# The low halves of the weights: subtracted on VectorE, or on GpSimd

## The chip, the cores and the metric

The kernel runs on one core of a Trainium2 chip, as one program with an instruction stream of its own for each engine: TensorE (PE in the profile), VectorE (DVE), ScalarE (ACT), GpSimd (POOL) and SyncE (SP). The engines meet at semaphores only. The metric is the device time of one execution in microseconds, as the median of three.

## The reference

A trunk of four layers on 512 tokens of width 1024, all in float32. Each layer has a token mixer (a 31-tap depthwise convolution in layers 0 and 3, a gated unit in layer 1, a 3-tap convolution in layer 2), a SwiGLU network of inner width 2816, and an embedding that is added through a gate. Cut to what matters here:

```python
for i in range(4):
    x = layer_norm(ALPHA * x + mixer(x), ln1_g[i], ln1_b[i])
    x = layer_norm(ALPHA * x + (silu(x @ w_gate[i]) * (x @ w_up[i])) @ w_down[i], ln2_g[i], ln2_b[i])
    x = x + sigmoid(x @ ple_w_gate[i]) * rms_norm(p[i] @ ple_w_proj[i], ple_norm_g[i])

def mixer_conformer_conv(x, ...):       # layers 0 and 3
    a, g = split(x @ w_pw1 + b_pw1)
    h = causal_depthwise_conv(a * sigmoid(g), w_dw) + b_dw     # 31 taps
    return silu(layer_norm(h, ln_g, ln_b)) @ w_pw2
```

## The kernel before

Every product in near-float32 precision is made of three matmuls in a shorter format. A number is split into a high part (rounded by a copy) and a low part (number minus high part), and a product is low*high + high*low + high*high. Activations are held transposed, channels on the partitions, in tiles of 128 x 512.

**Weight units.** All weights pass through a ring of `RING` = 4 slots. A unit is 256 rows by 512 columns of a weight, 128 x 1024 in a slot, and there are 432 of them. SyncE loads unit u into `raw` once `lo_ready` has counted unit u - 4. ScalarE makes `w_hi` from it (`split`, L854), when PE has finished unit u - 4 (`pe_done`). VectorE makes `w_lo` = `raw` - `w_hi` (`weight_lo`, L1164) and counts `lo_ready` up. PE waits for that count before it touches the unit (`lo_of_unit`), then runs 24 matmuls of 512 columns.

**Stages.** `plan()` lists them: `conv_in` (4 groups of 4 units, layers 0 and 3), `sgu_v`, `sgu_u`, `short_in`, `short_gate`, `mixer_out`, `ffn_in`, `ffn_out`, `ple_proj`, `ple_gate`. A group fills four PSUM banks; groups alternate between two sets of four.

**Order by hand.** Each engine's queue is in the order in which the code is written. VectorE has much else to do, so its weight subtractions are dealt out among the other work: `lo_to(end)` makes those up to unit `end`, `lo_more(n)` the next n. In `conv_in`, `convolve` puts one in after every third tap. In the loop of `ffn_in` four stand ahead of each group's own work.

**conv_in.** PE does 16 units, and then, by matmuls with diagonal matrices, 20 taps for each of four of the eight channel tiles (L813, 80 matmuls). VectorE does the other four tiles with all 31 taps and the last 11 taps of PE's four (L1452, L1456, one instruction a tap and tile). The sum over the first four tiles (`norm_centre_sum`, L1182 and L1184) goes to PE for a mean (`centre`, L630), which stands after the third of PE's four tiles. At the end VectorE adds PE's tiles (`norm_last`, L1213, L1208), and PE makes the statistics (`stats`, from L639) before the next stage can start. `gated_input` (L1464) makes the convolution's input from a group's PSUM banks and so frees them; PE's `take_half` waits for that two groups later.

**mixer_out and the second half of ffn_out.** There are eight such ends, two a layer. The 512 tokens are done in two halves of 256, so that VectorE and ScalarE normalise one half (`last_finish`: `half_evict`, `half_sums_of`, `half_root`, `half_scale`, `half_lo_pair`) while PE works on the other. PE's statistics matmuls L660 and L663 wait for the sums of VectorE (L1301 and L1308). Four `lo_more()` stand in `last_finish`, and further ones ahead of it.

**sgu_v** is the first stage of layer 1; L1547 frees a group's banks there, after the weight subtractions of the group ahead.

**GpSimd** fills three constants at the start and does nothing after them.

## Time and profile before

| | |
|---|---|
| Median of 3 runs | 2779.41 us (2775.84 to 2779.77) |
| The profiled execution's own time | 2779.41 us |
| Its span, first to last instruction | 2777.6 us |
| PE busy | 2633.5 us, 95% of the span |
| DVE busy | 1495.4 us, 54% |
| ACT busy | 944.1 us, 34% |
| POOL busy | 0.8 us |
| Weight subtractions on DVE | 432, 526.7 us |

The span is that of one profiled execution. Busy time is that of instructions which compute. A wait names the instruction that released it, and the line is that of the waiting and of the releasing instruction. The chain is followed from the last instruction back to what released each step, so that its shares say where time is spent one thing after the other. On a timeline "x6" is six like instructions in a row, with the time from the first one's start to the last one's end.

### The profile page before, as it was taken

To read this page: it belongs to the slowest core of one execution; us is meant where nothing else is said; L and a number is where in the kernel's file an instruction comes from. 1 tells how busy PE (TensorE), PEld (TensorE's weight loads), DVE (VectorE), ACT (ScalarE), POOL (GpSimd) and SP (SyncE) were. 2 spreads that over 40 slices of the span, in tenths; PEclk is the share of its full clock that TensorE was granted. 3 is DMA by queue.
4 is the path that set the end of the run, shared out by engine and by line. 5 is a ranking of instruction groups with operands and counts; after the bars stand their busy time and mean duration, and the time that the engine had idled before them with its cause. 6 is when DMAs were issued, how large, how long until landed. Compare 5 with 4: busy or idle time off the path is not lost.

```text
span 2777.6 us, 32955 instructions
## 1 busy us (share of the span) xinstructions
PE 2633.5 (95%) x13341; PEld 2212.5 (80%) x13341; DVE 1495.4 (54%) x1755; ACT 944.1 (34%) x1274; POOL 0.8 (0%) x7
## 2 busy tenths in 40 slices
PE   6978999999899899999999999999999978999998
PEld 5637888898788788888988888888988548888897
DVE  4998433266552664333664473332667987333365
ACT  3415422234323243222252243222254235222234
POOL 0000000000000000000000000000000000000000
PEclk9999999999999999999999999999999989999999
DMA  4202332222313123333223323233222102333221
GB/s 135 84 0 61 91 96 94 98 95 80 121 63 119 54 70 99 98 96 101 92 69 106 99 69 105 92 98 106 92 75 85 53 8 84 94 96 98 99 84 54
DMA packets 188020, 236.94 MB, mean 85 GB/s; under 512 B 14284, under 2 KB 132868, under 8 KB 187780
## 3 DMA queue, kind: packets, MB, share of 16 engines
q1 hardware_dynamic: 187908, 235.36, 26.4%
q8 instruction: 81, 1.33, 0.2%
q14 instruction: 31, 0.25, 0.0%
HBM read 233.21 MB, written 2.10 MB: 85 GB/s over the span
## 4 chain that ended last, share of the span: by engine, by line
PE 76%; DVE 18%; ACT 4%; issue 1%; SPq 0%; DMA 0%; DVEq 0%; ACTq 0%
PE psum L590 13%; PE psum L591 13%; PE psum L592 13%; PE psum L675 13%; DVE h_f L1456 7%; PE psum L605 5%; PE psum L604 5%; PE psum L603 5%; PE psum L580 2%; PE psum L581 2%; PE psum L586 2%; DVE w_lo L1164 2%; ACT a_hi L932 1%; ACT xf L937 1%; DVE rstd L1324 1%
## 5 line engine op out<-in xcount | busy, mean ns | idle before, releaser
L1164 DVE TENSOR_TENSOR w_lo<-raw,w_hi 128x1024 fp32r<-128x1024 f32 x432 | 526.7, 1223 | 980.2 <-ACT w_hi L854 979.3
L854 ACT CAST w_hi<-raw 128x1024 fp32r<-128x1024 f32 x432 | 451.8, 1050 | 1196.1 <-PE psum L592 660.3
L590 PE MATMUL psum<-a_hi,w_lo 128*128 128x512 f32 x1056 | 410.9, 389 | 0.0
L592 PE MATMUL psum<-a_hi,w_hi 128*128 128x512 f32 x1056 | 410.8, 389 | 0.0
L591 PE MATMUL psum<-a_lo,w_hi 128*128 128x512 f32 x960 | 373.5, 389 | 0.0
L675 PE MATMUL psum<-h_hi,w_hi 128*128 128x256 f32 x1072 | 245.7, 289 | 4.6 <-DVE h_hi L1338 4.3
L590 PE MATMUL psum<-h_hi,w_lo 128*128 128x512 f32 x632 | 246.2, 390 | 0.0
L592 PE MATMUL psum<-h_hi,w_hi 128*128 128x512 f32 x632 | 245.9, 389 | 0.0
L591 PE MATMUL psum<-h_lo,w_hi 128*128 128x512 f32 x632 | 245.9, 389 | 0.0
L592 PEld LDWEIGHTS psum<-a_hi,w_hi 128*128 128x128 f32 x1056 | 198.2, 188 | 41.1
L590 PEld LDWEIGHTS psum<-a_hi,w_lo 128*128 128x128 f32 x1056 | 198.2, 188 | 41.1
L1456 DVE SCALAR_TENSOR_TENSOR h_f<-h_f,prm 128x512 f32<-128x512 f32 x336 | 226.1, 745 | 0.2
L675 PE MATMUL psum<-a_hi,w_lo 128*128 128x256 f32 x704 | 196.2, 303 | 15.6 <-ACT a_hi L932 15.6
L591 PEld LDWEIGHTS psum<-a_lo,w_hi 128*128 128x128 f32 x960 | 180.2, 188 | 37.3
L675 PEld LDWEIGHTS psum<-h_hi,w_hi 128*128 128x128 f32 x1072 | 192.2, 197 | 7.5 <-DVE h_hi L1338 6.2
L675 PE MATMUL psum<-h_hi,w_lo 128*128 128x256 f32 x768 | 196.9, 286 | 0.0
L675 PE MATMUL psum<-a_hi,w_hi 128*128 128x256 f32 x704 | 191.7, 296 | 0.0
L605 PE MATMUL psum<-a_hi,w_hi 128*128 128x512 f32 x440 | 171.2, 389 | 0.0
L603 PE MATMUL psum<-a_hi,w_lo 128*128 128x512 f32 x440 | 171.2, 389 | 0.0
L675 PEld LDWEIGHTS psum<-a_hi,w_lo 128*128 128x128 f32 x704 | 145.4, 207 | 18.1 <-ACT a_hi L932 17.3
L675 PE MATMUL psum<-h_lo,w_hi 128*128 128x256 f32 x848 | 152.6, 283 | 0.0
L675 PEld LDWEIGHTS psum<-h_hi,w_lo 128*128 128x128 f32 x768 | 147.3, 192 | 1.3 <-issue 1.0
(231 smaller groups left out, 3884.6 us busy)
## 6 DMA issues: line engine op xcount, KB each, us to landing
raw<-in_ffn_w_gate_dram SPq DMA_DIRECT2D x176, 256.0 KB, 2.8
raw<-in_ffn_w_up_dram SPq DMA_DIRECT2D x176, 256.0 KB, 3.0
raw<-in_ffn_w_down_dram SPq DMA_DIRECT2D x176, 256.0 KB, 3.0
raw<-in_a_w_pw_dram SPq DMA_DIRECT2D x96, 256.0 KB, 3.1
raw<-in_ple_w_gate_dram SPq DMA_DIRECT2D x64, 256.0 KB, 3.0
raw<-in_b_w_in_dram SPq DMA_DIRECT2D x64, 256.0 KB, 3.0
raw<-in_c_w_in_dram SPq DMA_DIRECT2D x48, 256.0 KB, 2.9
raw<-in_b_w_out_dram SPq DMA_DIRECT2D x32, 256.0 KB, 3.0
```

Source lines behind the costliest of these rows:

```text
L580: pe.matmul(bank(grp.g, j), st, mv, start=(k == 0), stop=False)
L581: pe.matmul(bank(grp.g, j), st_hi, mv_hi, start=False, stop=False)
L590: pe.matmul(bank(grp.g, j), st_lo, mv_hi, start=(k == 0), stop=False)
L591: pe.matmul(bank(grp.g, j), st_hi, mv_lo, start=False, stop=False)
L592: done = pe.matmul(bank(grp.g, j), st_hi, mv_hi, start=False, stop=False)
L603: pe.matmul(bank(grp.g, j), st_lo, mv_hi, start=(k == 0), stop=False)
L604: pe.matmul(bank(grp.g, j), st_hi, mv_lo, start=False, stop=False)
L605: done = pe.matmul(bank(grp.g, j), st_hi, mv_hi, start=False, stop=(a == UK - 1))
L675: return pe.matmul(hcol(bank(grp.g, 2 * h + j // 2), j % 2), w, hcol(mv, h), start=start, stop=stop, skip_group_check=True)
L854: act.copy(hi_u[r], raw_u[r]).then_inc(hi_ready, 1)
L1164: dve.tensor_tensor(lo_u[u % RING], raw_u[u % RING], hi_u[u % RING].bitcast(F32), ALU.subtract)\
L1456: own.add(dve.scalar_tensor_tensor(y, x, w, y, ALU.mult, ALU.add))
```

## The change

The 432 weight subtractions leave VectorE's queue and stand in a loop on GpSimd, 108 times four, in the same order of units, each behind a wait for `hi_ready`. `lo_ready` is counted up by GpSimd. `weight_lo`, `lo_to`, `lo_more` and all calls of them go, and `lo_of_unit` is written out where it was used (SyncE, PE), with the same counts. Three other things move in VectorE's and PE's order:

- In `conv_in`, the input of the fourth group (`gated_input(s, s.groups[3])`) stood between taps 13 and 14 of channel tiles 2 and 3. It now stands behind the centre sum.
- PE's `centre` stands after the second of its four tiles and not after the third.
- In `mixer_out` the first half's `half_evict` and `half_sums_of` stand ahead of `half_first_sums(s, 1)` in all layers. That was so before too, save in layer 1.

```diff
@@ sync @@
-                    sp.wait_ge(*lo_of_unit(wait))
+                    sp.wait_ge(lo_ready, wait)
...
@@ gpsimd @@
+            with pool.Fori(0, totals["unit"] // RING) as it:
+                for r in range(RING):
+                    pool.wait_ge(hi_ready, it * RING + (r + 1))
+                    pool.tensor_tensor(lo_u[r], raw_u[r], hi_u[r].bitcast(F32), ALU.subtract)\
+                        .then_inc(lo_ready, 1)
...
@@ tensor @@
-                    pe.wait_ge(*lo_of_unit(grp.unit + ku))
+                    pe.wait_ge(lo_ready, grp.unit + ku + 1)
...
-                        if i == 2:
+                        if i == 1:
                             centre(s)
...
@@ vector @@
-            def weight_lo(u, passed=0):
-
-                dve.wait_ge(hi_ready, passed + u + 1)
-                dve.tensor_tensor(lo_u[u % RING], raw_u[u % RING], hi_u[u % RING].bitcast(F32), ALU.subtract)\
-                   .then_inc(lo_ready, 1)
...
             def last_finish(s, grp):
-                half_evict(s, grp, 0)
-                half_sums_of(s, 0)
-                if s.kind == "mixer_out" and grp.units == SKEW:
-                    half_first_sums(s, 1)
-                lo_more()
                 half_root(s, 0)
                 half_scale(s, 0, 0)
-                lo_more()
                 half_scale(s, 0, 1)
                 half_lo_pair(s, 0, 0)
                 half_scale(s, 0, 2)
                 half_lo_pair(s, 0, 1)
-                lo_more()
                 half_evict(s, grp, 1)
                 half_lo_pair(s, 0, 2)
-                lo_more()
                 half_sums_of(s, 1)
...
             def mixer_out(s):
                 first, last = s.groups
-                lo_to(last.unit + LEAD - 1)
                 last_enter(s, first)
-                lo_to(last.unit + LEAD)
                 half_centre(s, 0)
                 half_first_sums(s, 0)
                 half_centre(s, 1)
-                if last.units > SKEW:
-                    half_first_sums(s, 1)
-                lo_to(last.unit + last.units)
+                half_evict(s, last, 0)
+                half_sums_of(s, 0)
+                half_first_sums(s, 1)
                 last_finish(s, last)
...
                 for k in range(first, end):
-                    if k > first and (k - first) % 3 == 0:
-                        lo_to(min(lo_end[0] + 1, lo_end_at))
...
                     if grp.index == 2:
                         gated_input(s, s.groups[2])
-                        convolve(s, 2, *w, 4, 14, TAPS_A, "a_b_dw", fresh=False, lo_end_at=ahead)
-                        gated_input(s, s.groups[3])
-                        convolve(s, 2, *w, 14, TAPS_A, TAPS_A, "a_b_dw", fresh=False)
+                        convolve(s, 2, *w, 4, TAPS_A, TAPS_A, "a_b_dw", fresh=False)
                         norm_centre_sum(y)
                     if grp.index == 3:
+                        gated_input(s, s.groups[3])
                         own.settle()
...
                     for grp in s.groups[1:3]:
-                        for ku in range(grp.units):
-                            weight_lo(grp.unit + grp.units + ku, it * (2 * grp.units))
                         ffn_in_epilogue(grp, it * (2 * (grp.units - 1 + TILES)) + grp.mark,
...
```

What the engines' queues hold follows, at the places that matter. The first piece is VectorE in the first `conv_in`, from the first gated input on; `w_lo` are the weight subtractions, `h_f_58` the convolution's input and sums. Before:

```order
L1464 SCALAR_TENSOR_TENSOR h_f_58<-psum,prm,tmp 128x512 x2
L1452 TENSOR_SCALAR h_f_58<-h_f_58,prm 128x512 x2
L1456 SCALAR_TENSOR_TENSOR h_f_58<-h_f_58,prm 128x512 x4
L1164 TENSOR_TENSOR w_lo<-raw,w_hi 128x1024
L1456 SCALAR_TENSOR_TENSOR h_f_58<-h_f_58,prm 128x512 x6
L1164 TENSOR_TENSOR w_lo<-raw,w_hi 128x1024
```

The same place now, up to the centre sum `ysum`:

```order
L1431 SCALAR_TENSOR_TENSOR h_f_58<-psum,prm,tmp 128x512 x2
L1419 TENSOR_SCALAR h_f_58<-h_f_58,prm 128x512 x2
L1423 SCALAR_TENSOR_TENSOR h_f_58<-h_f_58,prm 128x512 x34
L1431 SCALAR_TENSOR_TENSOR h_f_58<-psum,prm,tmp 128x512 x2
L1423 SCALAR_TENSOR_TENSOR h_f_58<-h_f_58,prm 128x512 x26
L1419 TENSOR_SCALAR h_f_58<-h_f_58,prm 128x512 x2
L1423 SCALAR_TENSOR_TENSOR h_f_58<-h_f_58,prm 128x512 x6
L1431 SCALAR_TENSOR_TENSOR h_f_58<-psum,prm,tmp 128x512 x2
L1423 SCALAR_TENSOR_TENSOR h_f_58<-h_f_58,prm 128x512 x54
L1168 TENSOR_TENSOR tmp<-h_f_58 128x1024
L1170 TENSOR_TENSOR ysum<-tmp 128x512
L1431 SCALAR_TENSOR_TENSOR h_f_58<-psum,prm,tmp 128x512 x2
```

The taps now follow each other without a break, and the fourth gated input is behind `ysum`. The next piece is VectorE in `last_finish` of the first `mixer_out`, from the second pair's subtraction (`a_lo`) to the sums of the second half. Before:

```order
L1338 TENSOR_TENSOR a_lo<-xf,a_hi 128x2x256
L1164 TENSOR_TENSOR w_lo<-raw,w_hi 128x1024
L1291 TENSOR_TENSOR xf<-psum,xf 128x2x256 x2
L1338 TENSOR_TENSOR a_lo<-xf,a_hi 128x2x256
L1164 TENSOR_TENSOR w_lo<-raw,w_hi 128x1024
L1301 TENSOR_TENSOR tmp<-tmp,xf 128x256 x4
```

Now:

```order
L1324 TENSOR_TENSOR a_lo<-xf,a_hi 128x2x256
L1277 TENSOR_TENSOR xf<-psum,xf 128x2x256 x2
L1324 TENSOR_TENSOR a_lo<-xf,a_hi 128x2x256
L1287 TENSOR_TENSOR tmp<-tmp,xf 128x256 x4
```

Two weight subtractions are gone from between these steps. GpSimd's queue, whose loop of four runs 108 times, is now, behind its constants:

```order
L529 TENSOR_TENSOR w_lo<-raw,w_hi 128x1024
L528 REGISTER_ALU
L529 TENSOR_TENSOR w_lo<-raw,w_hi 128x1024
L528 REGISTER_ALU
L529 TENSOR_TENSOR w_lo<-raw,w_hi 128x1024
L528 REGISTER_ALU
L529 TENSOR_TENSOR w_lo<-raw,w_hi 128x1024
```

Nothing else stands in that queue, so each subtraction follows its `w_hi` directly.

## Rows read from the trace of the kernel before

**Rows 1.** Page of the profile, the span and section 1
```profile
span 2777.6 us, 32955 instructions
...
PE 2633.5 (95%) x13341; PEld 2212.5 (80%) x13341; DVE 1495.4 (54%) x1755; ACT 944.1 (34%) x1274; POOL 0.8 (0%) x7
```

**Rows 2.** Page, section 4, the chain that ended last, by line
```profile
PE psum L590 13%; PE psum L591 13%; PE psum L592 13%; PE psum L675 13%; DVE h_f L1456 7%; PE psum L605 5%; PE psum L604 5%; PE psum L603 5%; PE psum L580 2%; PE psum L581 2%; PE psum L586 2%; DVE w_lo L1164 2%; ACT a_hi L932 1%; ACT xf L937 1%; DVE rstd L1324 1%
```

**Rows 3.** Waits of PE: us in total, times, longest us
```profile
PE psum L639 <- DVE tmp L1208: 27.9, 2, 14.0
PE psum L660 <- DVE tmp L1301: 18.5, 8, 2.3
PE psum L675 <- ACT a_hi L932: 15.6, 8, 2.4
PE psum L580 <- DVE w_lo L1164: 13.1, 1, 13.1
```

**Rows 4.** Groups of DVE, shapes apart: busy us, mean ns, idle before
```profile
L1164 DVE TENSOR_TENSOR w_lo<-raw,w_hi 128x1024 fp32r<-128x1024 f32 x432 | 526.7, 1223 | 980.2 <-ACT w_hi L854 979.3
...
L1456 DVE SCALAR_TENSOR_TENSOR h_f<-h_f,prm 128x512 f32<-128x512 f32 x336 | 226.1, 745 | 0.2
...
L1413 DVE TENSOR_TENSOR a_f<-a_f 128x2048 f32<-128x2048 f32 x4 | 9.1, 2284 | 0.0
...
L1597 DVE TENSOR_SCALAR a_f<-a_f,small 128x2048 f32<-128x2048 f32 x4 | 5.1, 1342 | 0.0
```

**Rows 5.** DVE in order of time: start us, us, what it is
```profile
62.70 1.23 DVE L1164 TENSOR_TENSOR w_lo<-raw,w_hi 128x1024 fp32r<-128x1024 f32 x1 [1.69 <-ACT w_hi L854]
63.84 4.06 DVE L1456 SCALAR_TENSOR_TENSOR h_f<-h_f,prm 128x512 f32<-128x512 f32 x6
67.81 1.22 DVE L1164 TENSOR_TENSOR w_lo<-raw,w_hi 128x1024 fp32r<-128x1024 f32 x1
...
160.55 1.00 DVE L1452 TENSOR_SCALAR h_f<-h_f,prm 128x512 f32<-128x512 f32 x2
...
200.92 0.68 DVE L1213 TENSOR_TENSOR h_f<-psum,h_f 128x512 f32<-128x512 f32 x1
```

**Rows 6.** Groups of DVE in the stretch 57 to 160 us
```profile
L1164 DVE TENSOR_TENSOR w_lo<-raw,w_hi 128x1024 fp32r<-128x1024 f32 x12 | 14.6, 1218 | 1.7 <-ACT w_hi L854 1.7
```

**Rows 7.** PE in order of time, end of the first conv_in stage
```profile
170.31 0.79 PE L630 MATMUL psum<-ysum,ones_r 128*128 128x512 f32 x1
...
184.68 3.60 PE L813 MATMUL psum<-h_f 128*128 128x512 f32 x8
202.25 2.07 PE L639 MATMUL psum<-tmp,ones 128*128 128x512 f32 x2 [13.98 <-DVE tmp L1208]
```

**Rows 8.** DVE in order of time, ffn_out of layer 0
```profile
655.93 1.22 DVE L1164 TENSOR_TENSOR w_lo<-raw,w_hi 128x1024 fp32r<-128x1024 f32 x1
...
658.87 1.22 DVE L1164 TENSOR_TENSOR w_lo<-raw,w_hi 128x1024 fp32r<-128x1024 f32 x1
```

**Rows 9.** DVE in order of time, mixer_out of layer 0
```profile
242.63 1.22 DVE L1164 TENSOR_TENSOR w_lo<-raw,w_hi 128x1024 fp32r<-128x1024 f32 x1
...
257.31 1.22 DVE L1164 TENSOR_TENSOR w_lo<-raw,w_hi 128x1024 fp32r<-128x1024 f32 x1
```

**Rows 10.** DVE in order of time, sgu_v of layer 1
```profile
731.37 1.23 DVE L1164 TENSOR_TENSOR w_lo<-raw,w_hi 128x1024 fp32r<-128x1024 f32 x1 [4.22 <-ACT w_hi L854]
```

**Rows 11.** ACT in order of time, start of the program
```profile
21.18 4.25 ACT L873 CAST h_hi<-xf 128x512 fp32r<-128x512 f32 x8
```

**Rows 12.** PE in order of time, start of the program
```profile
28.04 0.77 PE L580 MATMUL psum<-h_hi,w_lo 128*128 128x512 f32 x1 [13.08 <-DVE w_lo L1164]
```

**Rows 13.** Groups of POOL, shapes apart
```profile
L525 POOL TENSOR_SCALAR_AFFINE_SELECT ident<-ident 128x128 f32<-128x128 f32 x1 | 0.3, 295 | 0.1
L522 POOL MEMSET ident<- 128x128 f32 x1 | 0.2, 205 | 0.3 <-POOLq L1674 0.3
...
L1674 POOL MEMSET const-float32-1.0<- 128x1 f32 x1 | 0.1, 99 | 0.0
```

More of the change, by code:

```diff
@@ L723, in last_group @@
                 for ku in range(whole, grp.units - 1):
-                    pe.wait_ge(*lo_of_unit(grp.unit + ku))
+                    pe.wait_ge(lo_ready, grp.unit + ku + 1)
                     half_by_k(s, grp, ku, 0)
@@ L727, in last_group @@
                         centre_half(s, ku)
-                pe.wait_ge(*lo_of_unit(grp.unit + grp.units - 1))
+                pe.wait_ge(lo_ready, grp.unit + grp.units)
                 half_by_tile(s, grp, grp.units - 1, 0, half_done)
@@ L739, in first_group @@
                 for ku in range(grp.units):
-                    pe.wait_ge(*lo_of_unit(grp.unit + ku))
+                    pe.wait_ge(lo_ready, grp.unit + ku + 1)
                     half_by_k(s, grp, ku, 0, normed, (lambda: stats_half(normed, 1)) if ku == 2 else None)
@@ L756, in embed, with group @@
                     last.then_inc(pt_done, 1)
-            def group(s, grp, passed=0):
+            def group(s, grp, u0):
                 for ku in range(grp.units):
-                    landed, count = lo_of_unit(grp.unit + ku)
-                    pe.wait_ge(landed, passed + count)
+                    pe.wait_ge(lo_ready, u0 + (ku + 1))
                     if s.kind == "ffn_out" and grp.index == 0:
@@ L781, in _ @@
                         continue
-                    group(s, grp)
+                    group(s, grp, grp.unit)
                     if s.kind == "sgu_v" and grp.index == 0:
@@ L804, in _ @@
                             pe.wait_ge(prod_ready, it * 2 + (s.prod0 + grp.index - 1))
-                            group(s, grp, it * per)
+                            group(s, grp, it * per + grp.unit)
                 if s.kind == "conv_in":
@@ L1157, in _ @@
             dve.wait_ge(prm_ready, 2)
-            lo_end = [0]
-            def weight_lo(u, passed=0):
-                dve.wait_ge(hi_ready, passed + u + 1)
-                dve.tensor_tensor(lo_u[u % RING], raw_u[u % RING], hi_u[u % RING].bitcast(F32), ALU.subtract)\
-                   .then_inc(lo_ready, 1)
-            def lo_to(end):
-                for u in range(lo_end[0], min(end, totals["unit"])):
-                    weight_lo(u)
-                lo_end[0] = max(end, lo_end[0])
-            def lo_more(n=1):
-                lo_to(lo_end[0] + n)
             def three(ap, n):
@@ L1377, in mixer_out @@
                 half_centre(s, 1)
-                if last.units > SKEW:
-                    half_first_sums(s, 1)
-                lo_to(last.unit + last.units)
+                half_evict(s, last, 0)
+                half_sums_of(s, 0)
+                half_first_sums(s, 1)
                 last_finish(s, last)
             def ffn_out_first(s):
-                grp = s.groups[0]
-                lo_to(grp.unit + 9)
                 embed(s, 0)
                 embed(s, 1)
-                lo_to(grp.unit + grp.units + LEAD - 1)
-                last_enter(s, grp)
-                lo_more()
+                last_enter(s, s.groups[0])
             def ple_proj(s):
-                for i in range(2):
-                    proj_out(s, i)
-                    lo_more()
+                proj_out(s, 0)
+                proj_out(s, 1)
             def ffn_out_last(s):
-                grp = s.groups[0]
                 for h in range(2):
@@ L1401, in ffn_out_last @@
                     half_first_sums(s, h)
-                lo_more()
                 rms_sum(s)
-                lo_more(3)
                 rms_scale(s)
-                lo_to(grp.unit + grp.units)
-                last_finish(s, grp)
+                half_evict(s, s.groups[0], 0)
+                half_sums_of(s, 0)
+                last_finish(s, s.groups[0])
             def rms_sum(s):
@@ L1438, in proj_out, with convolve @@
                 dve.tensor_copy(tiles(a_f32, PROJ + TILES * i, 4), bank(s.groups[i].g, 0, 4)).then_inc(proj_freed, 1)
-            def convolve(s, m0, w_name, w0, first, end, taps, bias, fresh=True, lo_end_at=0):
+            def convolve(s, m0, w_name, w0, first, end, taps, bias, fresh=True):
                 for k in range(first, end):
-                    if k > first and (k - first) % 3 == 0:
-                        lo_to(min(lo_end[0] + 1, lo_end_at))
                     for m in (m0, m0 + 1):
@@ L1507, in epilogue @@
                         own.settle()
[L1508 to L1509 removed]
+                        convolve(s, 0, *w, 0, 18, TAPS_A, "a_b_dw")
                         gated_input(s, s.groups[1])
[L1511 removed]
+                        convolve(s, 0, *w, 18, TAPS_A, TAPS_A, "a_b_dw", fresh=False)
                         own.settle()
[L1513 removed]
+                        convolve(s, 2, *w, 0, 4, TAPS_A, "a_b_dw")
                     if grp.index == 2:
                         gated_input(s, s.groups[2])
[L1516 to L1519 removed]
+                        convolve(s, 2, *w, 4, TAPS_A, TAPS_A, "a_b_dw", fresh=False)
                         norm_centre_sum(y)
                     if grp.index == 3:
+                        gated_input(s, s.groups[3])
                         own.settle()
@@ L1643, in _ @@
                     for grp in s.groups:
-                        if s.kind != "conv_in" or grp.index != 1:
-                            lo_to(grp.unit + grp.units + LEAD)
                         epilogue(s, grp)
@@ L1648, in _ @@
                 first, total = s.groups[0], len(s.groups)
-                lo_to(first.unit + first.units + LEAD)
                 ffn_in_epilogue(first, first.mark, (s.gate0 + 1, total * s.layer + 1), slice(0, 2 * SEQ))
@@ L1658, in _ @@
                                         it * 2 + (total * s.layer + grp.index))
-                lo_end[0] = s.groups[-1].unit + first.units + LEAD
 _INS = ["x", "p", "a_w_pw1", "a_b_pw1", "a_w_dw", "a_b_dw", "a_ln_g", "a_ln_b", "a_w_pw2",
```

14 lines of the change are left out of this document (4 added, 10 removed).

## The prediction

> **What bounds the kernel now.** I read the page's busy times first. PE is busy for 95% of the span and POOL for 0.8 us [rows 1], so TensorE sets the time and time can only be won or lost where it waits. The chain by line says where it does not set the end: the taps of the convolution on VectorE (L1456) hold 7% of it and the weight subtractions (L1164) 2% [rows 2]. The waits of PE price these places: 27.9 us in two waits for the sums at the end of `conv_in` (L639), 18.5 us in eight waits for the second half's sums (L660), 15.6 us behind them for ScalarE's `a_hi`, and 13.1 us once, at the start, for the first `w_lo` [rows 3]. The groups of VectorE then show what moves: 432 subtractions of 1.22 us, 526.7 us in all [rows 4]. Most cost nothing now, since they follow VectorE's idle time (980 us stand ahead of them, waiting for `w_hi`, in the same row). Those that count stand in a row of VectorE work for which PE waits.
>
> **The unknown on which the sign hangs.** Nothing in this trace shows GpSimd and VectorE at work side by side. I look at it as two questions.
>
> How long is a subtraction on GpSimd? Its own rows are small ones [rows 13]: a memset of one column takes 99 ns and of 128 columns 205 ns, so 0.83 ns a column to write; with one operand read (L525) 295 ns, so 1.54 ns a column, 0.71 more for the operand. Two operands: 0.1 + 1024 x 2.25 ns = 2.4 us, an estimate. The ends are 0.93 us (at the memset's rate), 1.7 us (at that of one operand) and 3.3 us (twice that). As throughput none of them matters: PE takes 2777.6 / 432 = 6.4 us a unit [rows 1, 4] and three further units are in the ring while one is made. GpSimd's subtractions stay hidden from PE in the long stretches, `ffn_in` above all.
>
> The Trainium skill (GPSIMD Engine Reference, § 3.1) gives 4497 ns for a two-operand add of 2048 columns, which would be about 2.25 us here, an estimate from that page; the sum by it would be 7 us lower than mine.
>
> What does it do to a VectorE instruction at the same time? Between nothing and keeping it waiting for its whole length. VectorE's own rows lean to the second: over 2048 columns a TENSOR_SCALAR, one SBUF operand, takes 1.34 us, and a TENSOR_TENSOR with two takes 2.28 us [rows 4]. Its rate hangs on operands from SBUF, so two of them leave no path unused that GpSimd could have. Nearly all that is at stake has two: the taps (L1456), the sums (L1301). I take full exclusion, in turns: GpSimd gets in behind the running VectorE instruction, and VectorE stands for 2.4 us.
>
> The Trainium skill (SBUF — State Buffer, § Who interferes with whom) says just this, that a VectorE instruction with two SBUF inputs and a GpSimd instruction that reads SBUF exclude each other and the later one waits for the whole of the first. It speaks against the change; no run here shows it yet. By it the sum is the one below, and without contact it would be rival 1's.
>
> **The sum, part by part.**
>
> *Start, -6 us.* PE's first weight matmul stands at 28.04 us, behind VectorE's eight `h_lo` and the first `w_lo` [rows 12]. ScalarE makes the first `h_hi` from 21.18 us on, eight in 4.25 us, so the first is there at 21.7, and all four `w_hi` were made ahead of it [rows 11]. GpSimd does `w_lo` from then on without VectorE. PE can start at about 21.9: 6 us earlier, and the first stage is PE's until VectorE's taps begin.
>
> *The two `conv_in` stages, +13.4 us each, +27.* From 57 us to the last sum VectorE has no pause but one of 1.7 us, and 12 subtractions stand in it [rows 6]. A subtraction takes 1.14 us of its queue (62.70 to 63.84), and six taps 3.97 us, so 0.66 each [rows 5]. Gone are 12 x 1.14 + 1.7 = 15.4 us. ScalarE and PE set when units come free, so still some 12 GpSimd subtractions fall into that stretch, each in front of a two-operand tap: 12 x 2.4 = 28.8 us. Net +13.4. VectorE reaches PE's last tile (L1213, now 200.92) at 214.3, and PE's statistics follow 1.3 us behind, as now (202.25) [rows 5, 7].
>
> Is PE later than that? Its `centre` moves ahead of the third tile: 20 taps take 17.3 us (170.94, where the L630 matmul lets the last tile begin, to 188.28), so PE comes to it at 153.0 instead of 170.31 [rows 7]. It needs `ysum`, ready now at 160.55 [rows 5], then at 172.6 (13.4 later, without the fourth gated input, two instructions at the taps' rate, 1.3 us), and the bank that this gated input frees, at 173.9. Behind the waiting `centre` stand two tiles, 34.7 us, so PE is done at 208.6, 5.7 us ahead of VectorE. PE also waits for banks in its last groups, since `gated_input` is late; that too is inside. So the moved `centre` costs nothing while VectorE is the later one, and 20 us of PE's wait only moves forward.
>
> *The eight ends of `mixer_out` and `ffn_out`, +28.* Of the subtractions there I count those that stand in VectorE's queue with PE behind them: two in each of the eight, just ahead of the second half's sums [rows 8], and two more in the three `mixer_out` of four units [rows 9]. That is 22. ScalarE makes `w_hi` in the same steps as now, so GpSimd's subtractions fall on the same steps. Each costs 2.4 instead of 1.14, so +1.26, together 27.7. The other subtractions of `last_finish` stand where VectorE waits for ScalarE, and I cost them at nothing; without that cover 16 of them would add another 20.
>
> *`sgu_v`, -2.* L1547 stands behind a subtraction of 1.23 us at 731.37, and PE behind L1547 [rows 10]. It reads PSUM and one SBUF operand, so GpSimd does not hold it up; twice 1.1 us gained.
>
> *Nothing:* the loop of `ffn_in`, where VectorE idles most of the time; the loads, whose slot is counted free 1 to 2 us later but whose cast waits longer for PE; the changed order in layer 1's `mixer_out`, where 2 us of first sums move behind the first half's, into the time in which ScalarE takes the moments.
>
> Sum: -6 + 27 + 28 - 2 = +47 us. The profiled execution took 2779.4 us itself, 1.8 over its span of 2777.6 [rows 1], and is the median of the three, so nothing is to be corrected: **2826 us**, 1.7% slower. With GpSimd at 1.7 us: conv 2 x 5.0, ends 22 x 0.56, sum +14, 2794. At 3.3 us: 2 x 24.2 and 22 x 2.16, sum +88, 2867. At 0.93 us it would be -21, 2758.
>
> **The rivals.**
>
> *1. The two engines do not touch each other: faster.* The place is VectorE's queue. The 15.4 us a `conv_in` stage go, VectorE is there at 185.5, and PE with its last tile at 188.3 becomes the later one; statistics at 189.6 instead of 202.25, -12.6 each. The ends give 22 x 1.14 = 25. Sum -6 - 25 - 25 - 2 = -58: 2721 us. It decides from the point where a GpSimd subtraction costs VectorE less than 1.14 us. For it speaks that no row shows contention; against it, the operand rates of rows 4.
>
> *2. They share, and what VectorE loses is about what it is spared.* Then conv gives only its 1.7 us pause twice and the ends nothing: -3 - 6 - 2 = -11, 2768 us.
>
> *3. VectorE's unbroken stream keeps GpSimd out.* The taps now follow each other without a break, 34 and 26 of them before the third gated input. GpSimd gets in only at breaks, and PE, with three units ahead, runs dry in `conv_in`: streams of 34 x 0.66 = 22 and 32 x 0.66 = 21 us, less the 16 us in hand (three units of 5.45, the 1.23 + 4.22 from one subtraction to the next in [rows 10]), put the end of its 16 units some 28 us later, its taps with them, from 188.3 to 216, so +15 a stage; the ends give their 25 back. Sum +30 - 25 - 8 = -3: 2776 us. The wait would then be PE's, on `w_lo` from POOL.
>
> **How the numbers follow.** Full exclusion in turns 0.66, no contact 0.20, sharing 0.07, starved GpSimd 0.07. Within 0.2% (5.6 us) of the time before is what a measurement of this kernel can hardly tell from no change. Slower is nearly all of the first case but its cheapest end, 0.65; within 0.2% the starved case, 0.07; faster the rest, 0.28. The first case by itself spans 2790 to 2867. Taking in sharing, starvation and a weak form of rival 1, the range is 2745 to 2870; what is left out is the full rival 1 and an even dearer exclusion, 2 in 10 together.
>
> **What the next profile would show.** Right: POOL busy about 432 x 2.4 = 1040 us; two-operand VectorE rows (L1423, the old L1456) with a mean well over 745 ns or with gaps between them while POOL works; PE's wait for the sums (L643, the old L639) still there, at 6 to 8 us, since `centre` (L634, the old L630) now waits some 20 us; PE's first weight matmul near 22 us. Wrong: L1423 at 745 ns and a pitch of 0.66 us beside a busy POOL (rival 1), with PE's statistics 2 us behind its last tap; PE waiting on `w_lo` with POOL as the releaser (rival 3). A GpSimd subtraction over 5 us would break the claim that it is hidden from PE.

## The result and the profile after

The changed kernel took 2841.9 us (median of 4 runs, 2841.1 to 2843.2) beside 2778.2 us for the kernel before: ratio 1.023, 95% interval 1.0212 to 1.0248, so 64 us slower. The forecast was 2826 us, 47 us slower. The result lies in the stated range of 2745 to 2870 us. The sign and the cause hold, but a term of 30 us was missing from the sum, and another was nearly twice too large.

The page after, span, section 1 and three groups (line, engine, operation; busy us, mean ns, idle before):

```profile
span 2841.2 us, 33654 instructions
...
PE 2661.6 (94%) x13341; PEld 2229.2 (78%) x13341; DVE 1155.2 (41%) x1323; ACT 945.9 (33%) x1274; POOL 1099.5 (39%) x439
...
L529 POOL TENSOR_TENSOR w_lo<-raw,w_hi 128x1024 fp32r<-128x1024 f32 x432 | 1098.6, 2548 | 1711.7 <-ACT w_hi L857 1711.4
...
L1423 DVE SCALAR_TENSOR_TENSOR h_f<-h_f,prm 128x512 f32<-128x512 f32 x336 | 270.0, 879 | 0.1
```

VectorE gave away 527 us of subtractions [rows 4] and its busy time fell by only 340 [rows 1]. Nearly all of the rest is time in which its own instructions stood still beside GpSimd's: in the run without reads, below, VectorE does the same work in 984.2 us, 171 less than here. The same 336 taps have a mean of 879 ns instead of 745 [rows 4]. A held instruction shows as a longer one, not as idle time.

PE's part: its idle time (span less busy) rose from 144.1 to 179.6 us, 35.5, and its busy time for the same 13341 matmuls by 28.1. Together that is the whole 63.6. The mean granted clock of the span is 0.975 before and 0.967 after. At full clock that would be 69 and 94 us less, an estimate that takes in the waits; so the clock explains most of the added busy time.

The waits of PE after (us in total, times, longest us):

```profile
PE psum L679 <- ACT a_hi L935: 23.7, 12, 2.9
PE psum L673 <- DVE a_f L1386: 23.0, 4, 5.7
PE psum L664 <- DVE tmp L1287: 19.4, 8, 2.6
PE psum L594 <- POOL w_lo L529: 17.2, 2, 9.3
PE psum L584 <- ACT a_hi L992: 13.0, 2, 6.5
PE psum L634 <- DVE h_f L1431: 10.1, 2, 5.1
PE psum L643 <- DVE tmp L1194: 9.4, 2, 4.8
...
PE psum L584 <- ACT h_hi L876: 6.4, 1, 6.4
```

Compared with [rows 3]: the start's wait fell from 13.1 to 6.4 us and is ScalarE's now; the statistics of `conv_in` (L643, the old L639) wait 9.4 instead of 27.9; the wait for ScalarE's `a_hi` (L679, the old L675) rose from 15.6 to 23.7; and three of the longer waits are new: for `rms_sum`'s vector sums (L673), for `w_lo` from POOL (L594), and `centre`'s (L634).

Both kernels give PE the same matmuls in nearly the same order. So each matmul's start in one trace can be set beside its start in the other, to read where the difference grows:

| place | forecast, us | measured, us |
|---|---|---|
| start | -6 | -5.6 |
| two `conv_in` stages | +27 | +8.4 and +6.6 |
| eight ends of `mixer_out` and `ffn_out` | +28 | +24.0 (four `mixer_out`), +5.7 (four `ffn_out`) |
| `sgu_v` | -2 | -6.2 |
| `rms_sum`, four times | 0 | +30.5 (8.0, 8.3, 7.2, 7.0) |
| sum | +47 | +63.4 |

**The missing term.** In the second half of `ffn_out`, ahead of `last_finish`, VectorE sums the squares of the projected embedding (L1413, L1415, L1417, after: L1382, L1384, L1386). PE's matmul over these sums, `rms_sum`, stands in the middle of its weight matmuls. In the kernel before, VectorE's queue has one `lo_more()` ahead of the sums and a `lo_more(3)` behind them. VectorE before, in layer 0, in order of time (start us, us), then PE:

```profile
602.82 1.22 DVE L1164 TENSOR_TENSOR w_lo<-raw,w_hi 128x1024 fp32r<-128x1024 f32 x1
603.96 2.28 DVE L1413 TENSOR_TENSOR a_f<-a_f 128x2048 f32<-128x2048 f32 x1
606.28 1.23 DVE L1415 TENSOR_TENSOR a_f<-a_f 128x1024 f32<-128x1024 f32 x1
607.54 0.69 DVE L1417 TENSOR_TENSOR a_f<-a_f 128x512 f32<-128x512 f32 x1
608.15 2.35 DVE L1164 TENSOR_TENSOR w_lo<-raw,w_hi 128x1024 fp32r<-128x1024 f32 x2
...
609.86 1.02 PE L669 MATMUL psum<-a_f,ones 128*128 128x512 f32 x2
```

The sums were ready at 608.23, 1.6 us before PE wanted them. After, the same place, GpSimd, VectorE, PE:

```profile
612.93 13.13 POOL L529 TENSOR_TENSOR w_lo<-raw,w_hi 128x1024 fp32r<-128x1024 f32 x4 [7.59 <-ACT w_hi L857]
...
613.65 2.51 DVE L1265 TENSOR_TENSOR tmp<-tmp 128x256 f32<-128x256 f32 x1
616.08 4.48 DVE L1382 TENSOR_TENSOR a_f<-a_f 128x2048 f32<-128x2048 f32 x1
620.60 3.26 DVE L1384 TENSOR_TENSOR a_f<-a_f 128x1024 f32<-128x1024 f32 x1
623.89 2.71 DVE L1386 TENSOR_TENSOR a_f<-a_f 128x512 f32<-128x512 f32 x1
...
626.66 2.08 PE L673 MATMUL psum<-a_f,ones 128*128 128x512 f32 x2 [5.74 <-DVE a_f L1386]
```

Four subtractions in a row, and each holds the VectorE instruction beside it by about 2.1 us: 2.51 for 0.43, 4.48 for 2.28, 3.26 for 1.23, 2.71 for 0.69. Before, one subtraction of 1.14 us of the queue stood ahead of the sums, and the other three behind them. GpSimd follows `w_hi` alone, so all four now fall beside the sums or just ahead of them. 8.3 us of holds for 1.1 make 7.2; less the 1.6 us that leaves a wait of 5.6, and the trace has 5.7. The rest of the 7.6 us a time goes with the clock. Windows of PE behind the wait in the changed kernel (window length, PE busy, the granted clock, DMA share, GB/s):

```profile
626.00:632.00 6.00, 5.34 (x19) 0.50 0.28 87
...
627.00:637.00 10.00, 10.00 (x60) 0.74 0.18 54
637.00:647.00 10.00, 10.00 (x86) 1.00 0.19 66
```

From 626 to 632 us the granted clock is 0.50, the lower of its levels of 1.2 and 2.4 GHz. Over the 10 us behind the wait it is 0.74, so 2.6 us are lost there, and it is 1.00 after them. The kernel before, with no wait here, has 1.00 from 600 to 650 us. Some of the 28 us of added busy time comes from these four places: here a wait costs PE more than it lasts.

**`conv_in`.** VectorE from 53 us on, then GpSimd:

```profile
53.26 22.61 DVE L1423 SCALAR_TENSOR_TENSOR h_f<-h_f,prm 128x512 f32<-128x512 f32 x34
75.79 1.40 DVE L1431 SCALAR_TENSOR_TENSOR h_f<-psum,prm,tmp 128x512 f32<-128x512 f32 x2
77.23 32.93 DVE L1423 SCALAR_TENSOR_TENSOR h_f<-h_f,prm 128x512 f32<-128x512 f32 x26
...
48.36 2.40 POOL L529 TENSOR_TENSOR w_lo<-raw,w_hi 128x1024 fp32r<-128x1024 f32 x1 [3.05 <-ACT w_hi L857]
...
57.73 20.34 POOL L529 TENSOR_TENSOR w_lo<-raw,w_hi 128x1024 fp32r<-128x1024 f32 x1 [6.98 <-ACT w_hi L857]
```

Two regimes stand side by side. The 34 taps run at 0.66 us each as if GpSimd were not there, and the subtraction that began at 57.73, with six taps behind the break and the seventh running, takes 20.34 us instead of 2.40. (A break is here anything that ends a run of overlapping taps, or a tap that was held.) The subtraction ends at 78.07, 2.3 us behind the start of the gated input (L1431), which reads PSUM and one operand from SBUF. Then the 26 taps take 32.93 us, 15.8 more than 26 x 0.66, since now GpSimd's subtractions go in turns with them. PE pays for the first regime with 9.3 us of wait for `w_lo`, and for the second at the end of the stage:

```profile
163.48 0.77 PE L634 MATMUL psum<-ysum,ones_r 128*128 128x512 f32 x1 [5.06 <-DVE h_f L1431]
...
196.92 3.60 PE L816 MATMUL psum<-h_f 128*128 128x512 f32 x8
205.09 1.67 PE L643 MATMUL psum<-tmp,ones 128*128 128x512 f32 x2 [4.57 <-DVE tmp L1194]
```

PE was done with its tile at 200.5, VectorE's sums came 4.6 us later. In [rows 7] PE waited 13.98 us here: its loss is no longer seen as one wait, but spread over the stage.

**`mixer_out`.** The first one loses 7.9 us. PE's wait for the second half's sums hardly grew (2.5 us at L664, before 2.3 at L660). Of the rest, 1.8 us are a new wait for `ysum` (L656, released by L1245), 3.4 are more wait for ScalarE's `a_hi`, which comes late behind held VectorE instructions (L1298 and L1318 took 2.9 and 2.8 us for 0.7), and the remainder is longer busy time.

### The profile page after: what moved, and what is told of

Its sections match the earlier page's. It is cut to its first block and busy times, and to the rows that moved or that the text cites. A ratio compares the mean times of both kernels' runs of the same rounds, so it can differ in the third digit from the quotient of the medians.

```text
span 2841.2 us, 33654 instructions
## 1 busy us (share of the span) xinstructions
PE 2661.6 (94%) x13341; PEld 2229.2 (78%) x13341; DVE 1155.2 (41%) x1323; ACT 945.9 (33%) x1274; POOL 1099.5 (39%) x439
## 5 line engine op out<-in xcount | busy, mean ns | idle before, releaser
L529 POOL TENSOR_TENSOR w_lo<-raw,w_hi 128x1024 fp32r<-128x1024 f32 x432 | 1098.6, 2548 | 1711.7 <-ACT w_hi L857 1711.4
L594 PE MATMUL psum<-a_hi,w_lo 128*128 128x512 f32 x1056 | 410.9, 389 | 0.0
L1449 DVE TENSOR_TENSOR tmp<-psum,tmp 128x1024 f32<-128x1024 f32 x40 | 49.0, 1225 | 713.5 <-ACT tmp L1006 713.5
L1423 DVE SCALAR_TENSOR_TENSOR h_f<-h_f,prm 128x512 f32<-128x512 f32 x336 | 270.0, 879 | 0.1
L594 PE MATMUL psum<-h_hi,w_lo 128*128 128x512 f32 x632 | 248.2, 393 | 17.2 <-POOL w_lo L529 17.2
L679 PE MATMUL psum<-h_hi,w_hi 128*128 128x256 f32 x1072 | 246.8, 289 | 8.8 <-DVE h_hi L1324 8.8
L594 PEld LDWEIGHTS psum<-a_hi,w_lo 128*128 128x128 f32 x1056 | 198.3, 188 | 41.1
L679 PE MATMUL psum<-a_hi,w_lo 128*128 128x256 f32 x704 | 199.9, 307 | 23.7 <-ACT a_hi L935 23.7
L679 PEld LDWEIGHTS psum<-h_hi,w_hi 128*128 128x128 f32 x1072 | 193.2, 197 | 13.6 <-DVE h_hi L1324 11.3
L679 PE MATMUL psum<-h_hi,w_lo 128*128 128x256 f32 x768 | 201.9, 292 | 0.0
L679 PE MATMUL psum<-a_hi,w_hi 128*128 128x256 f32 x704 | 194.7, 300 | 0.0
L679 PEld LDWEIGHTS psum<-a_hi,w_lo 128*128 128x128 f32 x704 | 148.2, 211 | 26.9 <-ACT a_hi L935 13.9
L679 PE MATMUL psum<-h_lo,w_hi 128*128 128x256 f32 x848 | 153.9, 285 | 0.9 <-DVE h_lo L1324 0.9
```

The costliest lines, as they stand in the source:

```text
L529: pool.tensor_tensor(lo_u[r], raw_u[r], hi_u[r].bitcast(F32), ALU.subtract)\
L594: pe.matmul(bank(grp.g, j), st_lo, mv_hi, start=(k == 0), stop=False)
L679: return pe.matmul(hcol(bank(grp.g, 2 * h + j // 2), j % 2), w, hcol(mv, h), start=start, stop=stop, skip_group_check=True)
L1423: own.add(dve.scalar_tensor_tensor(y, x, w, y, ALU.mult, ALU.add))
L1449: dve.tensor_tensor(prod, bank(grp.g, 2, 2), gate, ALU.mult).then_inc(prod_ready, 1)
```

## The experiments

**No reads by GpSimd.** In the changed kernel GpSimd writes zeros, in two memsets a unit, instead of subtracting; it waits and signals as before. What the kernel leaves out is the product with the weights' low half: it comes out as zero.

```diff
-                    pool.tensor_tensor(lo_u[r], raw_u[r], hi_u[r].bitcast(F32), ALU.subtract)
...
+                pool.memset(lo_u[u % RING].bitcast(F32)[:, 0:BANK], 0.0)
+                pool.memset(lo_u[u % RING].bitcast(F32)[:, BANK:2 * BANK], 0.0).then_inc(lo_ready, 1)
```

> The kernel after, with GpSimd filling w_lo with zeros (two memsets of 512 columns a unit, written out without the loop) instead of subtracting; the low*high third of every weight product is therefore zero. GpSimd's place, waits and signals are the same, but it reads nothing from SBUF. Exclusion theory (a GpSimd instruction that reads SBUF holds up a VectorE one with two SBUF operands): the hold goes, taps back at 745 ns mean, and the time is rival 1 of the prediction plus what the trace of after showed beyond it (start -6, conv_in -12.6 each, ends and rms sums -28, sgu_v -6): 2713 to 2725 us. Rival (delivery theory: the loss comes from w_lo reaching PE later or from the changed order): memsets are shorter, so a little faster, 2820 to 2842 us.

Measured: 2718.2 us, ratio 0.979 (0.9775 to 0.9807). Its groups, and the wait for the statistics:

```profile
L527 POOL MEMSET w_lo<- 128x512 f32 x432 | 229.7, 532 | 0.0
L526 POOL MEMSET w_lo<- 128x512 f32 x432 | 228.6, 529 | 2249.3 <-ACT w_hi L854 2249.3
L1420 DVE SCALAR_TENSOR_TENSOR h_f<-h_f,prm 128x512 f32<-128x512 f32 x336 | 224.0, 748 | 0.1
...
182.22 1.12 PE L640 MATMUL psum<-tmp,ones 128*128 128x512 f32 x2 [1.38 <-DVE tmp L1191]
```

The taps are back at 748 ns while GpSimd writes, and each `conv_in` stage is 13.9 and 13.2 us shorter than before. By this run the contact costs some 2841.9 - 2718.2 = 124 us, more than twice what the move gains without it (60). The wait at `rms_sum` is gone too, with the queues' order as in the changed kernel, so that order alone does not make it. What this run does not separate: the memsets are also shorter, 1.06 us a unit against 2.40, and PE multiplies by zeros in a third of its weight matmuls. The Trainium skill (SBUF — State Buffer, § Who interferes with whom) ties the exclusion to a GpSimd instruction that reads SBUF against a VectorE one with two SBUF inputs; the taps at 748 ns here and at 879 ns in the changed kernel agree with that.

Two instructions with one SBUF operand were held as well. VectorE scales with four `TENSOR_SCALAR` of 128x2048 in layer 1 (the old L1597), of 1.34 us each before [rows 4]; in the changed kernel two of them, beside subtractions, took 3.4 us:

```profile
L1561 DVE TENSOR_SCALAR a_f<-a_f,small 128x2048 f32<-128x2048 f32 x4 | 9.3, 2382 | 0.0
```

In the run with memsets three of the four took 1.63 us. So memsets do slow this instruction, though not the taps. Instructions that read PSUM were not held: the 40 of L1449 have a mean of 1225 ns beside subtractions, and 1217 before.

**Where it is lost: two halves of the change alone.** In the kernel before, GpSimd takes only the 12 subtractions that fall into the taps of each `conv_in` stage, from the stage's ninth unit on (first; `on_pool` names these units), or only the 160 of the `ffn_in` loops (second).

```diff
+            for u in range(totals["unit"]):
+                if on_pool(u):
...
+                    pool.tensor_tensor(lo_u[u % RING], raw_u[u % RING], hi_u[u % RING].bitcast(F32), ALU.subtract)\
+                        .then_inc(lo_ready, 1)
```

> The kernel before, with only the last 12 of the weight subtractions made during each of the two conv_in stages (units 8 to 19 counted from the stage's first) moved to GpSimd; order of everything else as before. Exclusion theory: per stage 15.4 us leave VectorE's queue and about 10.5 taps are each held up by 2.14 us (22.5 us), net +7 a stage: 2790 to 2796 us, with one GpSimd subtraction of about 20 us in the first stream of taps and a PE wait on it. Rival (the loss of after sits in the eight ends alone, conv_in is neutral): 2776 to 2780 us.

Measured: 2790.2 us, 1.0052 (1.0035 to 1.0069), 12.4 us slower.

```profile
L537 POOL TENSOR_TENSOR w_lo<-raw,w_hi 128x1024 fp32r<-128x1024 f32 x24 | 99.4, 4153 | 2093.8 <-ACT w_hi L866 2093.7
L1472 DVE SCALAR_TENSOR_TENSOR h_f<-h_f,prm 128x512 f32<-128x512 f32 x336 | 270.0, 880 | 0.2
...
PE psum L651 <- DVE tmp L1224: 24.2, 2, 12.1
PE psum L602 <- POOL w_lo L537: 17.4, 2, 9.3
```

24 subtractions are enough for all of the harm to the taps (880 ns) and for the same waits for `w_lo`, again with one subtraction of some 20 us a stage, hence the mean of 4153 ns.

```diff
+            for s in stages:
+                if s.kind == "ffn_in":
...
+                            pool.tensor_tensor(lo_u[r], raw_u[r], hi_u[r].bitcast(F32), ALU.subtract)\
+                                .then_inc(lo_ready, 1)
```

> The kernel before, with only the 160 subtractions of the four ffn_in loops (40 units each) moved to GpSimd. Theory of the prediction (they are hidden from PE): no change, 2776 to 2780 us, POOL busy 384 us. Rival (VectorE's hidden h_lo instructions, held up by GpSimd, delay the freeing of banks or the last hidden tiles at the end of the loop): 1 to 3 us a layer, 2782 to 2790 us.

Measured: 2777.5 us, 1.0000 (0.9991 to 1.001), with 160 subtractions of 2396 ns. Within the noise PE gains and loses nothing there.

**The missing term, tested.** In the changed kernel PE's `rms_sum` comes behind two further units of its half, so the vector sums have time:

```diff
-                    if ku == 3 and s.kind == "ffn_out":
+                    if ku == 5 and s.kind == "ffn_out":
```

> The kernel after, with PE's matmul for the embedding's mean square (rms_sum, L673) behind the sixth and not behind the fourth of its seven whole units in the second half of ffn_out; nothing else. Theory (the four waits of 5.7 us there are loss of their own, since PE stands in them with units ready): 4 x 7.6 us as the aligned traces show, 2810 to 2816 us. Rival (VectorE's rms work, later by the same held-up sums, would make the end of ffn_out late instead, so that the loss is given back): 2832 to 2842 us.

Measured: 2804.8 us, 1.0098 (1.0081 to 1.0115), 37 us off the changed kernel. No wait at L673 is left, and no other grew in its place:

```profile
PE psum L679 <- ACT a_hi L935: 23.6, 12, 2.9
PE psum L664 <- DVE tmp L1287: 18.1, 8, 2.6
PE psum L594 <- POOL w_lo L529: 17.2, 2, 9.3
```

That is more than the 30.5 of the table, and below the 2810 to 2816 expected. The loss was PE's alone and not one that VectorE's next sums would have taken up. Matched matmul by matmul with the changed kernel, some 34 us come at the four places, and 2.8 have come by the end of the first `mixer_out`, ahead of all that the edit touches; from 240 to 252 us the granted clock is 0.86 in the changed kernel and 1.00 here. Why the four places give 34 and not 30.5 is open.

**The order of `centre` and the fourth gated input**, both put back where they were:

```diff
-                        if i == 1:
+                        if i == 2:
                             centre(s)
...
-                        convolve(s, 2, *w, 4, TAPS_A, TAPS_A, "a_b_dw", fresh=False)
+                        convolve(s, 2, *w, 4, 14, TAPS_A, "a_b_dw", fresh=False)
+                        gated_input(s, s.groups[3])
+                        convolve(s, 2, *w, 14, TAPS_A, TAPS_A, "a_b_dw", fresh=False)
...
```

> The kernel after, with two pieces of the order of before put back: PE's centre behind the third of its four tiles, and the fourth gated input between taps 13 and 14 of channel tiles 2 and 3. Theory (VectorE ends conv_in, the moved centre costs nothing): 2838 to 2844 us; PE's 5.1 us wait at centre goes and its wait at the statistics (L643) grows by as much. Rival (PE's wait at centre is loss of its own): 5 us a stage, 2830 to 2834 us.

Measured: 2841.5 us, 1.0228 (1.0211 to 1.0245), the same as the changed kernel. PE's wait at `centre` is gone, and the one for the statistics is back:

```profile
PE psum L643 <- DVE tmp L1194: 24.3, 2, 12.2
```

The new wait at `centre` was 5.1 us a stage, and the one for the statistics is 7.5 longer without it. So this part of the change only moves PE's wait forward and costs nothing, as forecast.

**Letting GpSimd in.** If the 20 us subtraction made the loss of `conv_in`, breaks in the stream should win it back. Two ways, each after every third tap: VectorE waits for its own last write, or does a one-column instruction with one SBUF operand.

```diff
+                    if k > first and (k - first) % 3 == 0:
+                        own.settle()
```

> The kernel after, with VectorE waiting for its own last tap after every third tap (two instructions each) of a stream of taps, so that its reads of SBUF pause there; no other work. It asks why one GpSimd subtraction in each conv_in takes 20.3 us, in the first stream of 34 taps. Theory (GpSimd is kept out as long as VectorE's two-operand instructions overlap each other; a pause lets it in): the 20.3 us subtraction becomes under 4 us, PE's waits of 9.3 and 7.9 us on w_lo go; VectorE is held up three times more a stage (+2.1 each) and pays about 0.06 to 0.1 us for each of the pauses, so 2838 to 2850 us. Rival (something else than the overlap keeps it out, as the address): the 20 us subtraction stays, 2842 to 2850 us.

```diff
+                    if k > first and (k - first) % 3 == 0:
+                        own.add(dve.tensor_scalar(small[:, 124:125], ones[:, 0:1], 1.0, None, ALU.mult))
```

> The kernel after, with a VectorE instruction of one column and one SBUF operand after every third tap of a stream of taps. Theory (GpSimd gets in at an instruction that has no second SBUF operand, as it did at the gated input, L1431, at 75.8 us): the 20.3 us subtraction becomes under 4 us and PE's wait on it goes; time 2840 to 2852 us, since the 3 held-up taps more a stage cost what PE's waits did, and 27 small instructions cost some 0.1 us each a stage. Rival (only an instruction with a PSUM operand or of 0.66 us and more lets it in): the 20 us stays.

Measured: 2854.4 us, 1.0272 (1.0255 to 1.0289), and 2854.1 us, 1.0271 (1.0254 to 1.0288). Both came out 12 us slower than the changed kernel, above the 2838 to 2850 and 2840 to 2852 expected. Of the second:

```profile
55.74 5.45 POOL L529 TENSOR_TENSOR w_lo<-raw,w_hi 128x1024 fp32r<-128x1024 f32 x2 [6.97 <-ACT w_hi L857]
...
L1425 DVE SCALAR_TENSOR_TENSOR h_f<-h_f,prm 128x512 f32<-128x512 f32 x336 | 278.5, 895 | 0.1
...
PE psum L816 <- DVE h_f L1433: 25.1, 2, 12.9
```

The subtraction is let in (two in 5.45 us) and PE does not wait for `w_lo` any more. But each entry holds a tap, and waits of up to 12.9 us for the gated input's bank (L816) take the place of those of up to 9.3 for `w_lo`. The breaks themselves are part of the 12 us: the 48 small instructions are 7.0 us of VectorE. So letting GpSimd in won nothing. While it was kept out VectorE went at full rate, and that saved about as much as PE's wait for `w_lo` cost.

**When is it kept out?** The changed kernel with one such small instruction in the first stream only, ahead of the third tap pair (`k == 2`) or the fourth (`k == 3`), so that the subtraction arrives 5 or 3 taps behind it. Each is a single run.

```diff
+                    if first == 0 and end == 18 and k == 2:
+                        own.add(dve.tensor_scalar(small[:, 124:125], ones[:, 0:1], 1.0, None, ALU.mult))
```

> The kernel after, with one VectorE instruction of one column and one SBUF operand put into each first stream of taps, ahead of tap 2, so that GpSimd's ninth subtraction arrives five taps (3.3 us) behind it; in after it arrived seven taps (4.5 us) behind the last instruction without a second SBUF operand and was kept out for 20.3 us. Run-length theory (GpSimd is let in only up to some few overlapping two-operand instructions after a break; the latest entry seen so far was at the fifth): let in or kept out tells the border, and g_late must then be let in. Rival (that one arrival is kept out whatever stands ahead of it, unless the breaks repeat): kept out here and in g_late. Time 2838 to 2850 us either way.

> The same with the small instruction ahead of tap 3, so that the ninth subtraction arrives three taps (2.0 us) behind it. Run-length theory: let in, its subtraction under 4 us, PE's waits on w_lo of 9.3 and 7.9 us gone. Rival: kept out, 20 us. Time 2838 to 2850 us either way.

Measured: 2847.5 and 2845.0 us, so no gain here either. The first, then the second:

```profile
56.03 5.44 POOL L529 TENSOR_TENSOR w_lo<-raw,w_hi 128x1024 fp32r<-128x1024 f32 x2 [6.97 <-ACT w_hi L857]
76.38 14.37 POOL L529 TENSOR_TENSOR w_lo<-raw,w_hi 128x1024 fp32r<-128x1024 f32 x3 [5.33 <-ACT w_hi L857]
```

```profile
56.31 5.45 POOL L529 TENSOR_TENSOR w_lo<-raw,w_hi 128x1024 fp32r<-128x1024 f32 x2 [6.97 <-ACT w_hi L857]
...
98.42 12.83 POOL L529 TENSOR_TENSOR w_lo<-raw,w_hi 128x1024 fp32r<-128x1024 f32 x1 [4.56 <-ACT w_hi L857]
```

Both let the subtraction in. Over all the traces, those that arrive among the taps at up to the fifth behind a break take 2.4 to 3.0 us. Of those that arrive at the sixth to eighth, all but one (at the seventh, 2.9 us) were kept out, for 7.3 to 21 us, mostly until the run of taps ended (12.83 above, 20.34 in the changed kernel). What decides it stays open.

**Twice the subtraction.** GpSimd does each subtraction of the changed kernel two times.

```diff
+                    pool.tensor_tensor(lo_u[r], raw_u[r], hi_u[r].bitcast(F32), ALU.subtract).then_inc(lo_first, 1)
+                    pool.wait_ge(lo_first, it * RING + (r + 1))
                     pool.tensor_tensor(lo_u[r], raw_u[r], hi_u[r].bitcast(F32), ALU.subtract)\
```

> The kernel after, with each subtraction on GpSimd done twice (the second behind the first's signal; same result). Exclusion theory: every hold happens twice, if VectorE's two-operand instructions are waiting both times, so the loss against the kernel without contact (2718 us with memsets) grows from 124 us to roughly twice that: 2930 to 2980 us; POOL busy about 2200 us. Rival (what counts is w_lo's lateness for PE and not the hold): one more 2.4 us a unit is inside the three units that the ring holds, so under 2870 us.

Measured: 3052.7 us, 1.0994 (1.0962 to 1.1026), 211 us on top of the changed kernel, and 73 beyond the upper end of what was expected.

```profile
L1426 DVE SCALAR_TENSOR_TENSOR h_f<-h_f,prm 128x512 f32<-128x512 f32 x336 | 358.7, 1144 | 0.1
...
PE psum L819 <- DVE h_f L1434: 40.1, 2, 24.0
PE psum L676 <- DVE a_f L1389: 31.8, 4, 8.0
...
PE psum L597 <- DVE h_f L1434: 26.4, 1, 26.4
```

The loss grows with the number of holds. The rival, that `w_lo` reaches PE late, is out: PE's waits for `w_lo` from POOL are 14.4 us in all here, and 17.2 in the changed kernel. The size was missed: the expectation doubled the loss, and at least one cover that had held in the changed kernel falls here, at L597, where a wait of 26.4 us is new. The rest of the excess is not traced.

**The part that pays.** The kernel before, with only the first four subtractions on GpSimd, and in the first two groups of `sgu_v` one subtraction of VectorE moved behind the bias add for which PE waits. VectorE is idle beside the first two of the four. Its eight `h_lo`, each of two operands, stand beside the others and take 8.3 us instead of 4.9, but PE does not wait for them.

```diff
+            for u in range(RING):
+                pool.wait_ge(hi_ready, u + 1)
+                pool.tensor_tensor(lo_u[u], raw_u[u], hi_u[u].bitcast(F32), ALU.subtract).then_inc(lo_ready, 1)
...
-            lo_end = [0]
+            lo_end = [RING]
+            dve.wait_ge(lo_ready, RING)
```

> The kernel before, with three things taken from what after showed to be gains: the first four weight subtractions on GpSimd (start), and in the first two groups of sgu_v the last of the weight subtractions ahead of the group's bias add moved behind it. All others stay on VectorE. Theory: start -5.6, sgu_v -2 x 1.1 to 2 x 3, so 2766 to 2771 us. Rival (what is gained at the start is given back, since conv_in is ended by VectorE with its own fixed queue): 2774 to 2778 us.

Measured: 2767.1 us, 0.9959 (0.9945 to 0.9973): faster than both kernels by 11 and 75 us. PE's first weight matmul, at 28.04 in [rows 12]:

```profile
22.32 0.77 PE L583 MATMUL psum<-h_hi,w_lo 128*128 128x512 f32 x1 [5.85 <-ACT h_hi L876]
```

## Why the prediction was right, and where it failed

*Start, -6:* right, -5.6, by the path told: PE waits for ScalarE's `h_hi`.

*A subtraction takes 2.4 us:* right. 2.40 at 48.36 us, and some 366 of the 432 take just that. The whole group's mean of 2548 ns takes in the few that were kept out. By the Trainium skill (GPSIMD Engine Reference, § 3.1) the estimate was 2.25; the trace has 7% more.

*Full exclusion in turns:* the kind was right, with three corrections. A hold is 2.14 us (a tap of 2.88 for 0.74), somewhat under the 2.40 that the subtraction lasts. The reason given, that an instruction with one SBUF operand leaves a path free and one with two does not, leant on the `TENSOR_SCALAR` of 1.34 us, and just that one was held too. And the turns are not always taken: rival 3's mechanism, VectorE's stream that keeps GpSimd out, was real once in each `conv_in` stage, at 20.3 us and 9.3 and 7.9 us of wait for `w_lo`. The prediction set the two against each other as whole cases, and they share the stage.

*Two `conv_in`, +27:* too large, by nearly a factor of two; +15. The term that was mis-sized is 12 x 2.4 = 28.8 us of holding. Measured is 336 x (879 - 745) = 45 us over two stages, 22.5 each: between ten and eleven holds of 2.14, since while one subtraction stood kept out, none held a tap. VectorE came to PE's last tile at 203.75, which is 8.4 later than in [rows 5] once the earlier start of 5.6 is counted, not 13.4.

*`centre` waits some 20 us, the statistics 6 to 8:* the first was wrong, 5.1 us. PE, waiting for `w_lo` itself, was through the second tile at 158.4, where 153.0 less the 5.6 of the earlier start was reckoned, 11 us later. VectorE freed the bank at 163.3, where 173.9 less 5.6 was reckoned, 5 us earlier. The second wait is 4.6 to 4.8. The conclusion that the moved `centre` costs nothing held (the run with the old order: 2841.5).

*Eight ends, +28:* the sum is near, 29.7, the split is not: forecast were 14 subtractions x 1.26 = 17.6 for the `mixer_out` stages and 10.1 for `ffn_out`; it was 24.0 and 5.7. The path was partly another, too: PE's eight waits for the second half's sums rose from 18.5 to only 19.4 us, and the ones for `a_hi` and `ysum` took the loss. That the size fits is in part luck.

*`sgu_v`, -2:* too small, -6.2. PE's two waits there (L590 before, L594 after) fell by 2.2 us each, where 1.1 was counted, and the rest came with them. The run with the part that pays got about 5 from it.

*The step that failed* is the count of subtractions at the ends, with its premise that GpSimd's subtractions fall on the same steps as VectorE's did. It has the ones ahead of the second half's sums and names the others of `last_finish`, at no cost. The four around VectorE's sums for `rms_sum`, ahead of `last_finish` in each `ffn_out`, stand in neither, and so have no term. Nor do they fall on the same steps: VectorE's queue kept three of them behind the sums, and GpSimd has all four beside or just ahead of them. PE has 1.6 us of slack there, and four holds of 2.1 us for one own subtraction of 1.14 go past it. It was 30.5 us, of which 23.0 are waits and the rest goes with PE's clock behind them. (The 20 us for 16 uncovered subtractions in the prediction are others, those of `last_finish`.) Added to the sum it makes 77.5; the smaller `conv_in` takes off 12, `sgu_v` 4, and the ends add 2, which brings it to the table's 63.4. The `conv_in` term, too large, hid part of the missing one: without that luck the forecast would have been further off, at about 35 instead of 47.

*Not priced:* PE's clock behind a wait. 28.1 of the 63.6 us are PE's busy time for the same matmuls.

*Rival 1's arithmetic* (no contact, 2721 us) agrees with the run without reads, 2718: each `conv_in` stage gave 13.9 and 13.2 us there, forecast 12.6. What the places would yield without contact had been read rightly, and the price of the contact decided the sign.

## What to carry to other kernels

An instruction moved from VectorE to GpSimd costs there its length, and where it met a VectorE instruction that it holds, it cost VectorE nearly the same length again (2.14 us for 2.40). So look for the places where VectorE's work has only some microseconds of slack, not at VectorE's busy share. A queue ordered by hand also keeps work out of the way of what is urgent: on another engine that order is lost, and the work comes as soon as its input is there. List every result of the relieved engine for which PE waits or nearly waits, with its slack in us, before calling the rest free; and count a wait of PE with the slower clock that the trace shows behind it. When a move loses, try it on the few instructions on the path alone (here 4 of 432), where the engine that they leave is idle or has slack.

## What the runs showed of the hardware

- A GpSimd subtraction of 128x1024 (two SBUF operands, fp32) takes 2.40 us against 1.22 on VectorE, and holds a two-operand VectorE instruction beside it by 2.0 to 2.2 us, a tap by 2.14. The hold stands in that instruction's duration, whatever its length: 2.51 us for one of 0.43. So these two engines do not meet at semaphores only. GpSimd's memsets (0.53 us for 512 columns) show no such hold: taps at 748 ns.
- A one-operand `TENSOR_SCALAR` of 128x2048 (1.34 us) was held too, to 3.4 us by subtractions and to 1.63 by memsets. Instructions that read PSUM and one SBUF operand were not held: 1225 ns against 1217 (L1449).
- A GpSimd subtraction that came at the sixth to eighth two-operand tap behind a break was in all cases but one kept out, in the changed kernel for 20.3 us, while the taps ran at 0.66 us each; one that came at up to the fifth was let in. Breaks brought in by hand let it in, and made the kernel 12 us slower.
- Behind a wait of PE of 5.7 us the granted clock was 0.50, its level of 1.2 GHz, from 626 to 632 us, and 1.00 from 634 on; in the kernel before it was 1.00 there.
